# Norm rows spread by TensorE instead of loaded as broadcasts, unused halo rows left out, and adaLN units moved forward, in a two-layer decoder trunk on eight cores

## The edit

- Rows 20 to 23 of each half of `brow_raw` now take the four rows of the layernorm's gain and bias (each layer in its own block of columns), rows 24 and 25 the two rows of g_final. They come by eight small loads, issued ahead of unit 5; the bias rows are loaded there too, 20 rows for each half instead of 32. DVE blanks the 64 rows first, and SP waits for that (`rows_blank`).
- `spread_row` spreads one such row over 128 partitions by a matmul into bank 7, and ACT copies it to ln_gb or g_final. There are ten: after G0, A0, G1, V1 of layer 0 (ln_gb of layer 0), after FU1, FG2, FU2, FU3 of layer 0 (ln_gb of layer 1), after FG1 and FG2 of layer 1 (g_final). The three broadcast loads are gone.
- Of x_e and of the E half of layer 0's masks only partitions 64 to 127 are loaded; DVE blanks the rest at the start.
- The adaLN units of layer 0 stand two per block from A0 to U0, and one per block from U1. (1, SH_F) stands in layer 0, before T20, PB0, PB1 and T21, so that layer 1 has four units fewer and layer 0 four more. `ada` and `gain` have columns for both layers.

```diff
--- before.py
+++ after.py
@@ -47,6 +47,8 @@
 ROWS = 32
+LN_ROW, FINAL_ROW = 20, 24
+BROW_LOADS = 2 * (DEPTH + 2)
@@ -63,11 +65,11 @@
 for _l, _vector, _blocks in (
-        (0, (0, GT_M), ("A0", "A0", "G1", "G1")), (0, (0, SH_F), ("A1", "A1", "V0", "V1")),
-        (0, (0, SC_F), ("P0", "P0", "P1", "U0")), (0, (1, SH_M), ("U1", "T00", "T01", "T10")),
-        (0, (1, SC_M), ("PA0", "PA1", "POOL", "T11")), (0, (1, SC_F), ("T20", "PB0", "PB1", "T21")),
-        (0, (1, GT_F), ("PC0", "PC1", "OUT0", "OUT1")), (0, (0, GT_F), ("FG0",) * 4), (1, (1, GT_M), ("G0",) * 4),
-        (1, (1, SH_F), ("A1", "V1", "P1", "U1"))):
+        (0, (0, GT_M), ("A0", "A0", "G1", "G1")), (0, (0, SH_F), ("A1", "A1", "V0", "V0")),
+        (0, (0, SC_F), ("V1", "V1", "P0", "P0")), (0, (1, SH_M), ("P1", "P1", "U0", "U0")),
+        (0, (1, SC_M), ("U1", "T00", "T01", "T10")), (0, (1, SC_F), ("PA0", "PA1", "POOL", "T11")),
+        (0, (1, SH_F), ("T20", "PB0", "PB1", "T21")), (0, (1, GT_F), ("PC0", "PC1", "OUT0", "OUT1")),
+        (0, (0, GT_F), ("FG0",) * 4), (1, (1, GT_M), ("G0",) * 4)):
     for _q, _b in enumerate(_blocks):
@@ -76,9 +78,9 @@
 for _l, _vector, _blocks in (
-        (0, (0, GT_M), ("A1", "V0")), (0, (0, SH_F), ("P0",)), (0, (0, SC_F), ("U1",)), (0, (1, SH_M), ("PA0",)),
-        (0, (1, SC_M), ("T20",)), (0, (0, GT_F), ("FU0", "FG1")), (0, (1, SC_F), ("FG3",)), (1, (1, GT_M), ("A0", "G1")),
-        (1, (1, GT_F), ("V0", "V1")), (1, (1, SH_F), ("T00",))):
+        (0, (0, GT_M), ("A1", "V0")), (0, (0, SH_F), ("P0",)), (0, (0, SC_F), ("P1",)), (0, (1, SH_M), ("U1",)),
+        (0, (1, SC_M), ("PA0",)), (0, (1, SC_F), ("T20",)), (0, (1, SH_F), ("PC0",)), (0, (0, GT_F), ("FU0", "FG1")),
+        (1, (1, GT_M), ("A0", "G1")), (1, (1, GT_F), ("V0", "V1"))):
     for _q, _b in enumerate(_blocks):
@@ -104,12 +106,19 @@
+SPREAD_AFTER = {}
+for _l, _key, _blocks in ((0, 0, ("G0", "A0", "G1", "V1")), (0, 1, ("FU1", "FG2", "FU2", "FU3")), (1, DEPTH, ("FG1", "FG2"))):
+    for _k, _b in enumerate(_blocks):
+        SPREAD_AFTER[_l, _b] = (_key, _k)
+
 RESULTS = [("ada", *v, 0) for v in ADA_FIRST]
...
         RESULTS += [("ada", *u) for u in ADA_AFTER[_l, _b]]
+        if (_l, _b) in SPREAD_AFTER:
+            RESULTS.append(("row", *SPREAD_AFTER[_l, _b]))
@@ -310,9 +319,10 @@
     sel = place("sel", 40, f32r)
+    row_sel = place("row_sel", FINAL_ROW + 2 - LN_ROW, f32r)
     cact = place("cact", CT)
-    ada = place("ada", 6 * CT)
-    gain = place("gain", 2 * CT)
+    ada = place("ada", DEPTH * 6 * CT)
+    gain = place("gain", DEPTH * 2 * CT)
     bn = place("bn", 2 * 12)
@@ -414,7 +424,7 @@
         first_in, fix_in, cols_in, brow_in, xw_in, xe_in = (sem(n) for n in ("first_in", "fix_in", "cols_in", "brow_in", "xw_in", "xe_in"))
-        ws_in, ln_in, final_in, out_done = (sem(n) for n in ("ws_in", "ln_in", "final_in", "out_done"))
+        ws_in, rows_blank, row_one, out_done = (sem(n) for n in ("ws_in", "rows_blank", "row_one", "out_done"))
         raw_in = [sem(f"raw_in{k}") for k in range(RAW)]
@@ -464,6 +474,8 @@
         ada_summed = signal("ada_summed", SUMS)
+        row_made = signal("row_made", list(SPREAD_AFTER.values()))
+        row_kept = signal("row_kept", list(SPREAD_AFTER.values()))
         mean_done = signal("mean_done", [(l,) for l in layers])
@@ -495,22 +507,26 @@
                     sp.dma_start(x[W][:, :], x_in[0, :, :]).then_inc(xw_in, 16)
-                    sp.dma_start(x[E][:, :], x_in[1, :, :]).then_inc(xe_in, 16)
+                    sp.dma_start(x[E][P - OWN:P, :], x_in[1, P - OWN:P, :]).then_inc(xe_in, 16)
                     sp.dma_start(col[:, :], cols[:, :]).then_inc(cols_in, 16)
-                    sp.dma_start(brow_raw[0:2 * ROWS, :], brows[:, :]).then_inc(brow_in, 16)
+                if n == 5:
+
+                    sp.wait_ge(rows_blank, 1)
+                    for at in (0, ROWS):
+                        sp.dma_start(brow_raw[at:at + LN_ROW, :], brows[at:at + LN_ROW, :]).then_inc(brow_in, 16)
+                        for l in range(DEPTH):
+                            sp.dma_start(blk(brow_raw, l)[at + LN_ROW:at + LN_ROW + 4, :],
+                                         ln_rows[l:l + 1, :].rearrange("o (r n) -> (o r) n", n=NB)).then_inc(brow_in, 16)
+                        sp.dma_start(blk(brow_raw, 0)[at + FINAL_ROW:at + FINAL_ROW + 2, :],
+                                     final_row.rearrange("o (r n) -> (o r) n", n=NB)).then_inc(brow_in, 16)
                 if unit == ("w", 0, "A0", 0):
                     sp.dma_start(fix[:, N_FIRST:N_FIX], fixed[:, N_FIRST:N_FIX]).then_inc(fix_in, 16)
-                    sp.dma_start(ln_gb[:, :], ln_rows[0:1, :].to_broadcast([P, 2 * D])).then_inc(ln_in, 16)
-                    sp.dma_start(wsT[:, :], ws[0, :, :]).then_inc(ws_in, 16)
+                    sp.dma_start(wsT[:, 0:8 * P], ws[0, :, 0:8 * P]).then_inc(ws_in, 16)
+                    sp.dma_start(wsT[P - OWN:P, 8 * P:16 * P], ws[0, P - OWN:P, 8 * P:16 * P]).then_inc(ws_in, 16)
                 if unit == ("w", 0, "FG4", 0):
...
                     sp.wait_ge(*turn_done.at(0, "m", W, 1))
-                    sp.dma_start(ln_gb[:, :], ln_rows[1:2, :].to_broadcast([P, 2 * D])).then_inc(ln_in, 16)
                     sp.dma_start(wsT[:, 0:8 * P], ws[1, :, 0:8 * P]).then_inc(ws_in, 16)
-                if unit == ("w", 1, "FG4", 0):
-
-                    sp.wait_ge(*turn_done.at(1, "m", W, 1))
-                    sp.dma_start(g_final[:, :], final_row[0:1, :].to_broadcast([P, D])).then_inc(final_in, 16)
                 if n >= RAW:
@@ -609,6 +625,10 @@
                         nc.scalar.copy(blk(gt[vec], j), bank(RESULT_BANK)).then_inc(*gt_ready.up(al, vec, j))
+                if (l, b) in SPREAD_AFTER:
+                    key, k = SPREAD_AFTER[l, b]
+                    act.wait_ge(*row_made.at(key, k))
+                    nc.scalar.copy(blk(ln_gb if key < DEPTH else g_final, k), bank(RESULT_BANK)).then_inc(*row_kept.up(key, k))
@@ -616,7 +636,7 @@
             ada_rows(*ADA_FIRST[0])
-            act.wait_ge(brow_in, 16)
+            act.wait_ge(brow_in, 16 * BROW_LOADS)
             for l in range(DEPTH):
@@ -815,7 +835,7 @@
-                a = ada[:, vec * CT:(vec + 1) * CT]
+                a = ada[:, (6 * al + vec) * CT:(6 * al + vec + 1) * CT]
                 bias = {SH_M: "b_sh_m", SC_M: "b_sc_m", SH_F: "b_sh_f", SC_F: "b_sc_f"}[vec]
@@ -823,7 +843,8 @@
                 if vec in (SC_M, SC_F):
-                    g, name = (gain[:, 0:CT], "g_mix") if vec == SC_M else (gain[:, CT:2 * CT], "g_ffn")
+                    k = 2 * al + (vec == SC_F)
+                    g, name = gain[:, k * CT:(k + 1) * CT], "g_mix" if vec == SC_M else "g_ffn"
                     at = al * N_COL + COL[name]
@@ -880,7 +901,7 @@
                         i = V.tensor_scalar(to, tokens(l, kind, t, turn_bank(l, kind, t, j), c, 1),
-                                            c1(gain, k + ct), c1(ada, shift * CT + ct), ALU.mult, ALU.add)
+                                            c1(gain, 2 * l * CT + k + ct), c1(ada, (6 * l + shift) * CT + ct), ALU.mult, ALU.add)
                     return i
@@ -941,7 +962,7 @@
                     dve.wait_ge(fix_in, 16)
-                dve.wait_ge(ws_in, 16 * (l + 1))
+                dve.wait_ge(ws_in, 16 * (l + 2))
                 for k in range(len(TILES[l])):
@@ -969,14 +990,21 @@
+            V.memset(brow_raw[0:2 * ROWS, :], 0.0).then_inc(rows_blank, 1)
+            V.memset(x[E][0:P - OWN, :], 0.0).then_inc(blank, 1)
+            V.memset(wsT[0:P - OWN, 8 * P:16 * P], 0.0).then_inc(blank, 1)
             for l in range(DEPTH):
...
             V.tensor_copy(quad[:, :], ident[:, 0:P:32]).then_inc(quad_ready, 1)
+            V.tensor_tensor(row_sel[:, :], ident[:, LN_ROW:FINAL_ROW + 2], ident[:, ROWS + LN_ROW:ROWS + FINAL_ROW + 2],
+                            ALU.add).then_inc(row_one, 1)
             for t, arrived in ((W, xw_in), (E, xe_in)):
                 dve.wait_ge(arrived, 16)
+                if t == E:
+                    dve.wait_ge(blank, 1)
                 for j in range(2):
@@ -1043,7 +1071,7 @@
                     if j == 0:
-                        dve.wait_ge(ln_in, 16 * (l + 1))
+                        dve.wait_ge(*row_kept.at(l, 3))
                     for k, t in list(enumerate(TILES[l]))[j:j + 1]:
@@ -1186,7 +1214,7 @@
             normalize(DEPTH, "n1", W, None)
-            dve.wait_ge(final_in, 16)
+            dve.wait_ge(*row_kept.at(DEPTH, 1))
             own_rows = slice(P - OWN, P)
@@ -1288,6 +1316,15 @@
                     ada_sum(al, vec, j)
+                if (l, b) in SPREAD_AFTER:
+                    spread_row(*SPREAD_AFTER[l, b])
+
+            def spread_row(key, k):
+
+                free_result("row", key, k)
+                n = k if key < DEPTH else FINAL_ROW - LN_ROW + k
+                pe.matmul(bank(RESULT_BANK), c1(row_sel, n).to_broadcast([P, P]), brow[key % DEPTH][:, :],
```

(6 more changed lines are left out.)

## The program it belongs to

```python
D_MODEL, SEQ, DEPTH, CHUNK, CONV_WIDTH, D_FF = 1024, 512, 2, 128, 31, 2816
for l in range(DEPTH):
    ada = (silu(c) @ w_ada[l] + b_ada[l])[:, None, :]
    sh_m, sc_m, gt_m, sh_f, sc_f, gt_f = split(ada, 6)
    h = rmsnorm(x, g_mix[l]) * (1.0 + sc_m) + sh_m
    z = h @ w_in[l] + b_in[l]                      # u, v, p, a, a_gate, three gates
    y_a = spatial_gating(gelu(u), gelu(v), ...) @ w_pa[l]   # layernorm of v with sgu_ln_g, sgu_ln_b
    y_b = multiscale_pool(p, ...) @ w_pb[l]                 # windows 2, 4, 8, 16
    y_c = conformer_conv(a, a_gate, ...) @ w_pc[l]          # causal, 31 taps, layernorm, silu
    x = x + gt_m * ((g0 * y_a + g1 * y_b + g2 * y_c) @ w_out[l])
    h = rmsnorm(x, g_ffn[l]) * (1.0 + sc_f) + sh_f
    x = x + gt_f * ((silu(g_part) * u_part) @ w_ffn_out[l])
out = rmsnorm(x, g_final)
```

## The kernel as it stood

| what | value |
|---|---|
| median of the runs shown (2) | 708.68 us (707.86 to 709.5) |
| the profiled execution, device time | 706.25 us |
| its span, first to last instruction, slowest core | 704.4 us |
| spans of the eight cores | 697.3 to 704.4 us |
| busy: PE, DVE, ACT | 579.6, 469.1, 304.8 us |
| bytes moved by the core's DMA engines | 229.82 MB |
| weight units | 212 of 1 MiB |

### Profiler output for the unedited kernel

One profiled execution on the slowest core, in us unless ns is written; L12 is line 12 of the kernel. 1 busy time (PEld: TensorE's weight loads), 2 busy tenths in 40 slices (PEclk: granted clock), 3 DMA queues, 4 the chain that ended last, 5 costly groups with the idle time before them and its releaser, 6 DMA issues.

```text
span 704.4 us, 8206 instructions; the slowest of 8 cores (697.3 to 704.4 us)
## 1 busy us (share of the span) xinstructions
PE 579.6 (82%) x3040; PEld 370.9 (53%) x3040; DVE 469.1 (67%) x956; ACT 304.8 (43%) x405; POOL 0.2 (0%) x4
## 2 busy tenths in 40 slices
PE   2559999998999898668999992999988965966763
PEld 0247767765577666447888771877443411322210
DVE  4153689999998849468889683989998325211103
ACT  1034354563262658427787733776232431211100
...
GB/s 238 342 337 335 341 344 323 346 338 329 281 330 339 336 343 337 333 338 338 335 321 340 340 326 342 343 341 340 325 343 338 341 341 334 342 338 332 342 346 51
DMA packets 32247, 229.82 MB, mean 326 GB/s; under 512 B 3600, under 2 KB 3728, under 8 KB 4688
## 3 DMA queue, kind: packets, MB, share of 16 engines
...
HBM read 229.03 MB, written 0.26 MB: 325 GB/s over the span
## 4 chain that ended last, share of the span: by engine, by line
PE 37%; DMA 29%; DVE 27%; ACT 3%; issue 2%; SPq 1%; DVEq 0%; ACTq 0%
DMA raw<-weights_in 29%; DVE conv L933 10%; DVE wlo L806 8%; PE psum L1248 8%; PE psum L1250 7%; PE psum L1249 7%; PE psum L1238 5%; PE psum L1240 2%; PE psum L1302 2%; PE psum L1228 2%; ACT whi L544 1%; PE psum L1354 1%; PE psum L1422 1%; DVE h_whole L882 1%; DVE bn L1033 1%
## 5 line engine op out<-in xcount | busy, mean ns | idle before, releaser
L806 DVE TENSOR_TENSOR wlo<-raw,whi 128x1024 fp32r<-128x1024 f32 x184 | 217.8, 1222 | 40.2 <-ACT whi L544 39.6
L544 ACT CAST whi<-raw 128x1024 fp32r<-128x1024 f32 x184 | 185.7, 1051 | 102.8 <-DMA raw<-weights_in 86.0
L1248 PE MATMUL psum<-whi,h 128*128 128x512 f32 x256 | 108.9, 425 | 18.0 <-DVE wlo L806 15.9
L933 DVE SCALAR_TENSOR_TENSOR conv<-zc,col,conv 128x128 f32<-128x128 f32 (+1 forms) x480 | 116.1, 317 | 0.3
L1250 PE MATMUL psum<-wlo,h 128*128 128x512 f32 x256 | 103.1, 403 | 0.0
L1249 PE MATMUL psum<-whi,h 128*128 128x512 f32 x256 | 102.9, 402 | 0.0
L1302 PE MATMUL psum<-raw,cact 128*32 128x256 f32 x768 | 55.3, 419 | 27.8 <-DMA raw<-weights_in 24.6
L1248 PEld LDWEIGHTS psum<-whi,h 128*128 128x128 f32 x256 | 50.2, 196 | 35.7 <-issue 18.3
L554 ACT COPY half<-psum 64x512 f32<-64x512 f32 x38 | 21.9, 577 | 103.8 <-PE psum L1238 101.6
L1238 PE MATMUL psum<-raw,h_all 128*64 128x512 f32 x176 | 45.1, 647 | 15.4 <-DMA raw<-weights_in 15.0
L1249 PEld LDWEIGHTS psum<-whi,h 128*128 128x128 f32 x256 | 50.4, 197 | 11.9 <-issue 1.9
...
## 6 DMA issues: line engine op xcount, KB each, us to landing
raw<-weights_in SPq DMA_DIRECT2D x212, 1024.0 KB, 19.3
...
fix<-fixed_in SPq DMA_DIRECT2D x1, 704.0 KB, 33.5
...
```

Source lines behind the costliest of these rows:

```text
L544: nc.scalar.copy(hi_slot(s), raw_slot(s)).then_inc(*hi_done.up(s))
L806: V.tensor_tensor(lo_slot(s), raw_slot(s), hi_slot(s).bitcast(f32), ALU.subtract).then_inc(*lo_done.up(s))
L933: i = V.scalar_tensor_tensor(out=a, in0=zs, scalar=w, in1=a, op0=ALU.mult, op1=ALU.add)
L1248: pe.matmul(to, hi, w_hi, start=start, stop=False)
```

## A guess before measuring

Bytes on the DMA stream were taken to set the end: 9.5 (bytes) - 0.5 (half tiles) + 0.5 (broadcast rate) + 2.2 (stop) = 11.7 us, from 708.68 to 697.0 us; forecast 694.5 to 701, 8-in-10 range 693.5 to 704.5.

## Timing with the edit

New time over old: 0.983, so faster.

| | before | changed |
|---|---|---|
| median of 14 and 15 runs | 708.01 us | 705.39 us |
| lowest run | 706.34 us | 692.90 us |
| ratio | | 0.983, interval 0.9805 to 0.9847 |
| profiled execution, its span | 706.25, 704.4 us | 693.87, 692.1 us |
| spans of the eight cores | 697.3 to 704.4 us | 686.9 to 692.1 us |

By the ratio the kernel saves 12.3 us of 708; the forecast was 11.7, a ratio of 0.9835. The gain is under 2%, with an interval clear of 1.

The account below looks back on a forecast made before the run.

Parts of the forecast that it names:

- Bytes set the end: Whole span: the DMA stream sets the end, so 3.20 MB fewer bytes save 9.5 us.
- rival B: Layer 0: work on DVE bounds it and the stop stays; only later savings count, 4.7 us, giving 704.0 us; chance 0.13.
- The stop at 165 us: From 165 to 190 us the stream stops at times; moved adaLN units let DVE catch up, saving 2.2 us.
- The gain of the early loads: Ahead of the stop: fewer bytes for ln_gb, x_e, masks and bias rows let everything arrive 5 us earlier.
- The term of 0.17 us for the small loads: Start: bias rows shrink from 256 to 160 KB, eight small norm-row pieces add 40 KB; 0.17 us saved by bytes.
- The late stretch: Later stream: no broadcast loads of layer 1's ln_gb and g_final, 4.7 us saved by bytes.
- The broadcast's lower rate: Window with layer 1's ln_gb and masks: 318 GB/s against 338.5; 0.5 us goes if the broadcast is to blame.
- a cost of 0.5 us for the half tiles: Loads of half of x_e and masks into 64 partitions take longer than by bytes, costing 0.5 us.
- Work added is hidden: Ten spreads, 4.9 us of PE and 5.9 us of ACT, run beside the stream; DVE's memsets lie in a wait.
- The tail: After the last landing: the 11.5 us of DVE's tail and the store are not touched by the change.
- Does the stream run dry elsewhere?: Layer 0's FFN and layer 1: no stop; least issue-to-landing time in layer 1 is 11 us, 5 above dry.
- The number: Whole kernel: likeliest time 697.0 us against the median 708.68, a gain of 11.7 us or 1.7%.

Follow-up runs that it names:

- e1: Changed kernel with ln_gb of layer 1 and g_final loaded as broadcasts again, six of ten spreads gone; 697.67 us, ratio 0.990 to the kernel before.
- e3: Changed kernel with the old places of the adaLN units, so the saved bytes alone; 696.57 us, ratio 0.985 to the kernel before.
- e12: The changed kernel itself, measured again on a third chip; 698.2 us, ratio 0.9913 to the kernel before.
- e2: Kernel before with only the changed kernel's order of adaLN units, all loads as before; 704.32 us, ratio 0.9993.
- e5: Changed kernel with sixteen small loads in place of eight, the second eight to rows nobody reads; 701.2 us, ratio 0.9939 to the kernel before.
- e4: Changed kernel with one 256 KB load for norm and bias rows in place of the eight small ones; 703.6 us, ratio 0.9944 to the kernel before.
- e13: The kernel before, unaltered, profiled again on the third chip; its last unit lands at 687.5 us in the mean of eight cores.
- e6: Changed kernel with each of the ten spreads' matmul and copy made three times; 703.1 us, ratio 0.9951 to the kernel before.

## Review

### Why the prediction was right, and where it was off

- **Bytes set the end.** Right. The bytes fell by 3.21 MB, and the last landing followed: 12.4 us earlier on the slowest core, 12.9 in the mean. e1 shows it for the late bytes, e3 for the early ones, and rival B falls with e3. It holds where the granted clock is high; on a core at 0.81 PE takes part in setting the end (e12).
- **The stop at 165 us.** Right in place, cure and size: 2.0 us against 2.2. e2 shows that the order alone cures it, e3 that the bytes alone don't. That reserve there would be 16 to 19 us is what the row has (16.7 to 19.6).
- **The gain of the early loads** was mis-sized at one spot. By unit 5 about 0.7 us should have been won (0.95 of bytes, less 0.25 for one half tile), and 0.1 was. The term of 0.17 us for the small loads had their bytes alone, and e5's second eight cost 0.2 us each beyond bytes; but one load in place of the first eight (e4) brings unit 5 forward by 0.2 to 0.4 us only, so part of the missing 0.6 us stays unexplained. By unit 17 the 4.2 us are what the terms give (4.8 less 0.5).
- **The late stretch** brought more than the late bytes: 6.4 us behind unit 58 in the changed kernel, and 5.9 from e13 to the six cores of e12 at 0.90 and more, for 4.65 forecast. The two profiles of the kernel before differ by 2.2 us there, and e1's six cores, with the late broadcasts back, are 2.2 us under e13. So the surplus isn't the broadcasts'; its cause is open.
- **The broadcast's lower rate.** The 0.5 us of this term are not shown: 327 GB/s in place of 318 on the profiled core, but 331 and 332 in the mean of the eight. It stood against a cost of 0.5 us for the half tiles, which no run measured by itself, so the sum does not show an error in either.
- **Work added is hidden.** Right for the time (e6). One wait that I had excluded did come: PE stood 1.7 us for a row's copy at 140 us, with the stream at 0.99. DVE's memsets and SP's wait cost nothing that shows: 0.92 of share in the first 30 us before and after.
- **The tail** stayed at 11.6 us, as said.
- **Does the stream run dry elsewhere?** This step failed in part, twice. I forecast a least reserve of 11 us in layer 1 and called it safe by 5, from one core of one profile. The profiled core has 9.8, but the seven others of the same execution, at mean clocks of 0.926 to 0.939, have 5.7 to 8.6 from 500 to 565 us, and core 6 has 8.4 from 445 to 500 us, where I had named 9 as the least. The share from 525 to 550 us is 0.96 on core 0, so even at a high clock the stream stops there for about 1 us. And I did not ask what PE needs when it is granted less. At 0.81 through 350 to 440 us the reserve falls to 4.7 us and the share over 400 to 500 us to 0.89 (e12, core 6), and the gain of such a core is about half (5.9 us instead of 12.7, with e5 as the kernel). The four moved units have a part in that at most: e3 has them in layer 1 and stops at 400 us as well.
- **The number.** The ratio is 0.983 for the result and 0.991 for e12, which would be 702.5 us against the median of 708.68: still in the range, but a gain of 6.2 us where I had 11.7. That the likeliest value was hit owes something to the draw of granted clocks, which is no part of the prediction.
